# Hybrid decoder layer: another order of ScalarE's and VectorE's work around the merge norm and the third norm

## What was changed

On ScalarE, the square sum of the attention half now comes ahead of the high part of block N_WO + 2, and that block's high part comes after `half_hi(merge, 0)`; the second `half_hi` of the merge comes ahead of two other blocks. On VectorE, the scaling of the attention half and both `half_lo` of the merge come ahead of the low parts of blocks N_WO + 2 and N_WO + 3. TensorE's nine unread products are removed. Around the third norm VectorE does one half of block N_GU[0] + 1 between the two scalings and the other after the norm, and block N_GU[1] + 1 only after its wait for 1/rms; block N_DOWN[0] moves into chunk 0, behind the first hidden rows.

```diff
--- before.py
+++ after.py
@@ -1046,7 +1046,6 @@
                     mem_keys(2 * (n + 2 - K_GROUPS) + 1)
             attended(SBH - 1)
             values_copied(SBH - 1)
-            next_hi(N_WO + 2)
             act.wait_ge(sb_att["av"], SBH)
             square_sum(bank(6), NT + MERGE_COL, merge["sum_h"], 1, SBW)
 
@@ -1071,9 +1070,10 @@
                 square_sum(h_own[:, cb * BANK:(cb + 1) * BANK], H_COL + 2 * k + cb, own_norm["sum_h"], 2 * k + cb + 1, BANK)
 
             half_hi(merge, 0)
+            next_hi(N_WO + 2)
+            half_hi(merge, 1)
             next_hi(N_WO + 3)
             next_hi(N_MK[2])
-            half_hi(merge, 1)
             load_gains(own_norm, "mix_post_g", "xa_pre_g")
             mem_values(0, 0)
             next_hi(N_XQ)
@@ -1169,6 +1169,15 @@
                 dve.tensor_tensor(ring_lo(n)[:, at], ring_raw(n)[:, at], ring_hi(n)[:, at].bitcast(F32), ALU.subtract)\
                    .then_inc(ring_lo_done, 1)
 
+            def next_lo_half(n, part):
+
+                half = block_width(n) // 2
+                at = slice(part * half, (part + 1) * half)
+                dve.wait_ge(ring_hi_done, n + 1)
+                op_done = dve.tensor_tensor(ring_lo(n)[:, at], ring_raw(n)[:, at], ring_hi(n)[:, at].bitcast(F32), ALU.subtract)
+                if part:
+                    op_done.then_inc(ring_lo_done, 1)
+
             def pre_norm(s, t, src, gain):
                 if t >= 2:
                     dve.wait_ge(s["turned"], t - 1)
@@ -1445,11 +1454,6 @@
                     dve.scalar_tensor_tensor(normed[:, 0, 0:SW], u_row[:, :], rstd[:, c:c + 1], gain_pre[:, 0:SW],
                                              ALU.mult, ALU.mult).then_inc(merge["normed"], 1)
 
-            next_lo(N_WO + 2)
-            dve.wait_ge(merge["rstd_h"], 1)
-            dve.scalar_tensor_tensor(normed[:, 0, SW:D], bank(6), rstd[:, NT + c:NT + c + 1], gain_pre[:, SW:D],
-                                     ALU.mult, ALU.mult).then_inc(merge["normed"], 1)
-
             def half_lo(s, n):
                 cb = n % 2
                 at = slice(cb * NK // 2, (cb + 1) * NK // 2)
@@ -1494,8 +1498,13 @@
                         gained(*half_at)
 
             half_lo(merge, 0)
+            c = MERGE_COL
+            dve.wait_ge(merge["rstd_h"], 1)
+            dve.scalar_tensor_tensor(normed[:, 0, SW:D], bank(6), rstd[:, NT + c:NT + c + 1], gain_pre[:, SW:D],
+                                     ALU.mult, ALU.mult).then_inc(merge["normed"], 1)
+            half_lo(merge, 1)
+            next_lo(N_WO + 2)
             next_lo(N_WO + 3)
-            half_lo(merge, 1)
             next_lo(N_MK[2])
             next_lo(N_XQ)
             own_scaled(NORM2, 0, 1.0)
@@ -1546,17 +1555,19 @@
             next_lo(N_XO + 3)
             own_scaled(NORM3, 0, 1.0)
             next_lo(N_GU[0])
+            next_lo_half(N_GU[0] + 1, 0)
             own_scaled(NORM3, 1, 1.0)
             own_residual(NORM3)
             half_lo(own_norm, 2 * NORM3)
             half_lo(own_norm, 2 * NORM3 + 1)
-            for n in range(N_GU[0] + 1, N_DOWN[0] + 1):
-                next_lo(n)
+            next_lo_half(N_GU[0] + 1, 1)
+            next_lo(N_GU[1])
             dve.wait_ge(own_norm["rstd_h"], NORM3 + 1)
             rstd_n = rstd[:, H_COL + 2 * NORM3:H_COL + 2 * NORM3 + 1]
 
 
             ahead = N_DOWN[0] + 1
+            next_lo(N_GU[1] + 1)
             for j in range(CHUNKS):
                 dve.wait_ge(ffn2["gate"], j + 1)
                 if j >= 2:
@@ -1564,12 +1575,12 @@
                 dve.scalar_tensor_tensor(own_hid[:, j % 2, :], bank(2 + j % 2)[:, COLS:2 * COLS], rstd_n,
                                          own_gate[:, j % 2, :], ALU.mult, ALU.mult).then_inc(ffn2["hid"], 1)
                 block_ahead = range(ahead + 3 * j, min(ahead + 3 * j + 3, len(stream)))
-                for n in block_ahead[:1]:
+                for n in block_ahead[:1] if j else (N_DOWN[0],):
                     next_lo(n)
                 dve.wait_ge(ffn2["hid_hi"], j + 1)
                 dve.tensor_tensor(own_hid_lo[:, j % 2, :], bank(4 + j % 2)[:, 0:COLS],
                                   own_hid_hi[:, j % 2, :].bitcast(F32), ALU.subtract).then_inc(ffn2["hid_full"], 1)
-                for n in block_ahead[1:]:
+                for n in block_ahead[1:] if j else block_ahead:
                     next_lo(n)
             for cb in range(2):
                 own_scaled(NORM4, cb, 0.5)
@@ -1920,8 +1931,6 @@
             unstack(SBH - 1)
             mem_values(0, 0, (1,))
             pe.wait_ge(xkv["k_done"], 4)
-            for n in range(9):
-                pe.matmul(bank(0), m_hi[:, n % NK, 0:P], m_hi[:, 2 * (n % 4):2 * (n % 4) + 2, :], start=True, stop=True)
             turn_half(merge, 1)
             for cb in range(2):
                 own_rows(cb, N_WO + 2 * cb, act_hi, act_lo, whole, merge["x_full"])
```

## What the kernel has to compute

```python
    merged = jnp.concatenate([rmsnorm(out_a, sgu_out_g[l]), rmsnorm(out_b, sb_out_g[l])], axis=-1)
    h = h + rmsnorm(merged @ w_out[l], mix_post_g[l])

    c = memory_cross_attention(rmsnorm(h, xa_pre_g[l]), rmsnorm(mem, mem_norm_g[l]),
                               xa_w_q[l], xa_w_kv[l], xa_w_o[l])
    h = h + rmsnorm(c, xa_post_g[l])

    f = swiglu(rmsnorm(h, ffn2_pre_g[l]), ffn2_w_gate[l], ffn2_w_up[l], ffn2_w_down[l])
    h = h + 0.5 * rmsnorm(f, ffn2_post_g[l])
```

## Where the time went without the edit

| | |
|---|---|
| median of 3 runs | 1017.57 us (1017.32 to 1018.78) |
| profiled execution, its own time | 1018.91 us |
| span of its slowest core (core 0) | 1016.9 us; the others from 1011.6 us |
| busy share of that core | TensorE 97%, VectorE 60%, ScalarE 47%, GpSimd 33% |
| granted TensorE clock, mean by core | 0.993 to 0.998 |
| transfers | 198.71 MB, mean 195 GB/s |

### One profiled run, no edit

The page is one execution under the profiler, slowest core; times in us unless marked ns, Lnnn a source line. Parts: engine busy times, 40 slices in busy tenths (PEclk is TensorE's granted clock), DMA queues, the critical chain, the costliest instruction groups (busy, mean ns, idle before and its releaser), DMA issues.

```text
span 1016.9 us, 12145 instructions; the slowest of 8 cores (1011.6 to 1016.9 us)
## 1 busy us (share of the span) xinstructions
PE 983.9 (97%) x4705; PEld 814.9 (80%) x4705; DVE 613.5 (60%) x558; ACT 477.4 (47%) x623; POOL 337.5 (33%) x284
## 2 busy tenths in 40 slices
PE   3999999999999999999999999999999999999996
PEld 2988778888888888878888888888877788877885
DVE  5895556656555455446463516775374577569885
ACT  5742333333333333344454315653463576458773
POOL 3787687687736426404000000542000001012000
PEclk9999999999999999999999999999999999999999
DMA  8246686686633233265995527433452289999940
GB/s 245 87 120 217 248 294 232 248 286 216 222 142 114 74 124 113 85 236 217 305 325 182 203 83 248 148 122 93 168 205 83 72 263 316 330 338 315 325 152 21
DMA packets 55017, 198.71 MB, mean 195 GB/s; under 512 B 5424, under 2 KB 5936, under 8 KB 45488
## 3 DMA queue, kind: packets, MB, share of 16 engines
q1 hardware_dynamic: 53376, 192.70, 55.8%
q10 hardware_dynamic: 1584, 5.24, 1.8%
HBM read 157.03 MB, written 40.89 MB: 195 GB/s over the span
## 4 chain that ended last, share of the span: by engine, by line
PE 73%; DMA 13%; POOL 8%; DVE 2%; ACT 1%; issue 1%; SPq 1%; POOLq 0%; ACTq 0%
PE ps L1585 23%; PE ps L1587 22%; PE ps L1586 22%; DMA down_steps<-down_raw 6%; POOL down_sums L672 5%; DMA down_raw<-in_ffn_w_down 5%; PE ps L1829 1%; DMA x_rows<-in_x 1%; POOL block_sums L625 1%; DMA unit_raw<-in_ffn_w_gate 1%; PE ps L1848 1%; SPq L486 1%; PE ps L1840 1%; PE ps L1715 1%; POOL hid_sums L660 1%
## 5 line engine op out<-in xcount | busy, mean ns | idle before, releaser
L1585 PE MATMUL ps<-rights,left_ring 128*128 128x512 f32 (+1 forms) x636 | 243.6, 383 | 3.9 <-ACT sum L869 1.8
L1587 PE MATMUL ps<-rights,left_ring 128*128 128x512 f32 (+1 forms) x636 | 242.8, 382 | 0.0
L1586 PE MATMUL ps<-rights,left_ring 128*128 128x512 f32 (+1 forms) x636 | 242.8, 382 | 0.0
L1585 PEld LDWEIGHTS ps<-rights,left_ring 128*128 128x128 f32 x636 | 120.1, 189 | 29.2 <-DVE left_ring L1226 2.6
L1587 PEld LDWEIGHTS ps<-rights,left_ring 128*128 128x128 f32 x636 | 120.0, 189 | 23.2
L1586 PEld LDWEIGHTS ps<-rights,left_ring 128*128 128x128 f32 x636 | 120.1, 189 | 22.6
L1226 DVE TENSOR_TENSOR left_ring<-block_sums,left_ring 128x512 fp32r<-128x512 f32 x84 | 85.0, 1019 | 46.7 <-ACT left_ring L822 46.5
L1226 DVE TENSOR_TENSOR left_ring<-unit_raw,left_ring 128x512 fp32r<-128x512 f32 x63 | 69.1, 1098 | 57.7 <-ACT left_ring L822 57.7
L822 ACT ACTIVATE left_ring<-unit_raw 128x512 fp32r<-128x512 f32 x63 | 39.0, 630 | 120.6 <-PE ps L1587 49.1
L625 POOL TENSOR_TENSOR block_sums<-unit_raw 128x512 f32<-128x512 f32 x42 | 61.8, 1471 | 55.0 <-DVE left_ring L1226 51.7
L822 ACT ACTIVATE left_ring<-block_sums 128x512 fp32r<-128x512 f32 x84 | 52.5, 626 | 38.9 <-PE ps L1587 33.8
(11 more groups left out here) (419 smaller groups left out, 2275.9 us busy)
## 6 DMA issues: line engine op xcount, KB each, us to landing
ring_def<-down_steps SPq DMA_DIRECT2D x25, 512.0 KB, 7.2
unit_raw<-in_ffn_w_gate SPq DMA_DIRECT2D x22, 512.0 KB, 6.8
unit_raw<-in_ffn_w_up SPq DMA_DIRECT2D x22, 512.0 KB, 6.6
down_raw<-in_ffn_w_down SPq DMA_DIRECT2D x11, 1024.0 KB, 6.2
down_steps<-down_sums SPq DMA_DIRECT2D x11, 1024.0 KB, 6.1
down_steps<-hid_sums SPq DMA_DIRECT2D x11, 768.0 KB, 5.1
ring_def<-in_ffn_w_gate_up SPq DMA_DIRECT2D x7, 1024.0 KB, 8.9
ring_gh<-down_steps SPq DMA_DIRECT2D x12, 512.0 KB, 7.5
```

Source lines behind the costliest of these rows:

```text
L1585: pe.matmul(dst, lh, rh, start=first, stop=False, skip_group_check=read_on_the_way)
L1586: pe.matmul(dst, lh, rl, start=False, stop=False, skip_group_check=read_on_the_way)
L1587: return pe.matmul(dst, ll, rh, start=False, stop=last, skip_group_check=read_on_the_way)
```

## Timing with the edit

About level: a run takes 0.18% less time than it did.

The median of the changed kernel is 1018.0 us (1015.33 to 1160.72, 20 runs), beside 1019.55 us for the kernel before in the same comparison (1017.32 to 1163.65, 20 runs). Both medians contain disturbed runs; over the undisturbed ones the medians are 1016.4 and 1018.5 us, and the ratio is 0.9982, 95% interval 0.9974 to 0.9991. The changed kernel is faster by 0.18% or 1.8 us, not by the 3.0 us of the prediction. The profiled execution took 1016.25 us, with spans of 1009.9 to 1014.5 us (core 2 the slowest).

A forecast was written before the change was run, and what follows sets the result against it. The prediction saw TensorE held at the merge norm by the ScalarE, GpSimd and VectorE chain, and by waits in the third norm. Gains of 2.3 + 0.7 = 3.0 us off 1017.57 gave 1014.5 us, range 1012.9 to 1016.5.

The forecast's parts named there:

- The merge norm: Merge norm: square about 1.2 us earlier, GpSimd freed of VectorE's subtraction for another 1.2 us; transposes begin about 2.3 us earlier.
- The filler: TensorE ahead of the merge norm's transposes: nine unread products (2.20 us) and a 0.31 us wait go, clock staying full.
- the prediction's way to a slower end: Around the merge norm, without filler TensorE's clock falls; 5.5 us of products at half speed cost 5.5 us more: 1020 us; slower 0.06.
- The third norm: Third norm: waits of 0.51 us (0.67 with refill) and 1.26 us removed, most of the latter given back; 0.7 us gained.
- the slack that the prediction gave them: Merge norm: the blocks now split later have about 2 us of slack before their products.
- the prediction's milder risk: Second norm or feed-forward: the saved time turns into waits for VectorE, and the time stays near 1016 us.

## Looking back

### Why the prediction was wrong

**The main cause of the measured outcome.** The change made the kernel 1.8 us faster (ratio 0.9982, interval 0.9974 to 0.9991), where 3.0 us were forecast. It is the sum of two things of opposite sign. The edits of the merge norm alone (the earlier square and scaling, and the nine unread products taken out) gave a ratio of 0.9973 (0.9964 to 0.9982), about 2.8 us of the kernel's time, and 2.5 us of TensorE's time from the merge norm to its last product. The new order of VectorE's work around the third norm, alone in the kernel before, made it slower, 1.0012 (1.0002 to 1.0021), about 1.2 us; in TensorE's time it costs 0.8 to 1.0 us on seven cores, and 1.4 us on the eighth, which has an extra gap elsewhere. The sum forecast for these two parts was 2.3 + 0.7 us.

**The merge norm: right, and nearly to the size.** The prediction expected 2.3 us from an earlier square (1.2 us) and a freed GpSimd step (1.2 us). The square moved forward by 1.17 us, GpSimd's step fell from 1.71 to 0.19 us, and the first product behind the norm came 2.63 us sooner. The wait chain of the kernel before ran through a step of one column on GpSimd which started at 833.00 and ended at 834.71, 0.04 us after the end of VectorE's subtraction of a block out of two SBUF tensors. Without that subtraction beside it the same step took 0.19 us. The Trainium skill, page "SBUF — State Buffer", section "Who interferes with whom", states that a VectorE instruction with two SBUF inputs contends with a GpSimd instruction that reads SBUF. The traces agree: 1.71 against 0.19 us here. In the third norm the two GpSimd steps took 4.39 and 2.48 us beside a row of such subtractions; in the changed kernel the first took 1.21 us beside one half of a subtraction (909.65 to 910.87) and the second 0.55 us in VectorE's pause behind it. Before (timeline of GpSimd, core 0) and after:

```profile
914.24 4.39 POOL L729 TENSOR_SCALAR sums<-sums 128x1 f32<-128x1 f32 x1 [2.81 <-ACT square_out L749]
918.71 2.48 POOL L730 TENSOR_TENSOR rstd<-sums,half_pow 128x1 f32<-128x1 f32 x1
```

```profile
909.79 1.21 POOL L729 TENSOR_SCALAR sums<-sums 128x1 f32<-128x1 f32 x1 [2.81 <-ACT square_out L749]
911.08 0.55 POOL L730 TENSOR_TENSOR rstd<-sums,half_pow 128x1 f32<-128x1 f32 x1
```

**The filler: right in this combination, wrong as a view of what it is.** The prediction held the nine unread products for filler whose removal is free as the gap closes. It closes, the granted clock stayed at 1.00, and with the products left in the changed kernel TensorE lost 1.9 us again. When they alone were taken out of the kernel before, with the chain unmoved, TensorE waited 2.44 us. On six of the eight cores the granted clock then fell to 0.50 (the 1.2 GHz level) for some 3 us, and TensorE's time to its last product grew by 1.1 to 1.5 us. On the other two the wait was as long (2.43 us), the clock stayed at 1.00, and the time did not grow. So the products did hold the clock, and the prediction's way to a slower end, a clock that falls once they are gone, is real where the gap stays open, though not on every core; its price was set too high, 5.5 us against at most 1.5 us, as on core 0 only the transposes and some five products ran slowly. What decides between the six cores and the two stays open. The Trainium skill, page "TensorE: Matmul & The Clock Gate", section "What's actually happening", names the two levels 1.2 and 2.4 GHz for an idle and a busy array; the traces agree, with a granted clock of 0.50 or 1.00 on either side of each change.

**The third norm: the step that failed.** The prediction gave it 0.7 us of gain: 0.51 us for a gate-up block in time, 1.26 us for the first hidden rows (the gated rows that a chunk's down product reads), most of it given back one chunk later. It cost 0.8 to 1.0 us of TensorE's time instead. The first part came: the wait for the block is gone. The subtraction of that block in two halves, added to the merge edits alone, shortened TensorE's time by 0.2 to 0.5 us. The rest had the wrong sign: more was given back than gained, since of the 1.26 us only 0.71 us went and two new waits came. VectorE now waits for 1/rms before one block (the second gate-up block of chunk 1) and does the down block behind the first hidden rows. The prediction counted VectorE's subtractions as a row without gaps and left out ScalarE, which writes each block's high part, loads a table (1.28 us), forms the gate, and writes two more blocks before the high part of the hidden rows (timeline of ScalarE, changed kernel, core 0):

```profile
915.21 1.28 ACT L1141 ACT_TABLE_LOAD   x1
916.50 0.47 ACT L1141 ACTIVATE own_gate<-ps,rstd 128x256 f32<-128x256 f32 x1
916.88 1.90 ACT L758 ACTIVATE ring_i_r<-ring_k 128x2048 fp32r<-128x2048 f32 x1
918.68 1.90 ACT L758 ACTIVATE ring_a_r<-ring_def 128x2048 fp32r<-128x2048 f32 x1
920.49 0.36 ACT L1149 ACTIVATE own_hid_hi<-ps 128x256 fp32r<-128x256 f32 x1
```

VectorE reaches the first hidden rows early and then idles: 0.75 us for a block's high part, 0.91 us for the gate, 1.19 us for the high part of the hidden rows. The three block subtractions that the old order had partly behind it then all lie ahead of the second hidden rows. TensorE waited 0.55, 0.71 and 1.20 us in the first two chunks (core 0). In the old order VectorE filled the same time with the blocks themselves, and TensorE waited once for hidden rows, 1.26 us. With the halves kept and only those two blocks put back into their old places, VectorE's idle time was 0.59 us instead of 2.85 us and TensorE's time 1.0 to 1.5 us shorter; the kernel's own time was not settled for this version. The two moves were not run apart, so how the 1.0 to 1.5 us split between them stays open.

**What was not the cause.** That TensorE merely arrived sooner at a third norm that was not ready: with the edits of the merge norm alone it arrived 2.4 us sooner and had the old waits, 0.49 and 1.24 us.

**The blocks moved back in the merge norm** had the slack that the prediction gave them: no wait for them appears. About 0.3 us of the merge's gain was lost between the second and the third norm (2.75 us ahead at the one, 2.44 us at the other). Nearly all of it goes at the first two products behind the second norm, which start 2.54 and 2.46 us ahead. In the changed kernel a pause of 0.22 us without a named releaser stands before their weight load, and the first of them starts 0.79 us after VectorE began the low parts of their left operand (854.62 and 855.41 on core 0); before it was 1.60 us (858.35 and 859.95). This points to VectorE's low part as the new limit there, a small piece of the prediction's milder risk that the saved time turns into waits for VectorE; as the profile marks no wait, it is not shown.

### What to carry to other kernels

A wait of the busiest engine that is removed by doing less ahead of it is only moved, if the engine that was relieved has the same work left: follow it up to its next deadline, and count the idle time which the new order opens in it, with the queue of every engine that feeds it, table loads included. Before taking filler products out, close the gap that they fill. Where GpSimd's small steps lie on the chain, look at what VectorE runs beside them.

### What the runs showed of the hardware

A GpSimd step on one column took 0.27 us with no such subtraction beside it (at 908.30 in the kernel before) and 4.39 us beside VectorE's subtractions of two SBUF tensors, passing the end of one at 916.37 without getting in. A GpSimd step beside a VectorE subtraction that reads one operand from PSUM (830.12 to 830.67 against 830.28 to 830.97) kept its 0.55 us. A wait of 2.43 or 2.44 us of TensorE on all eight cores brought the granted clock down to 0.50 on six of them, within the wait (core 0) or up to about 1.3 us behind its end (core 6), and left it at 1.00 on two; with 0.31 us, or with the gap closed, it stayed at 1.00.
